# Seven products from an earlier pair in three feed-forward stages, with the third token sum in PSUM banks of its own

**Profile.** The page is one execution under the profiler, slowest core; times in us unless marked ns, Lnnn a source line. Parts: engine busy times, 40 slices in busy tenths (PEclk is TensorE's granted clock), DMA queues, the critical chain, the costliest instruction groups (busy, mean ns, idle before and its releaser), DMA issues. The chain is left out here.

```text
span 2115.9 us, 36255 instructions
## 1 busy us (share of the span) xinstructions
PE 2106.0 (100%) x12994; PEld 1855.3 (88%) x12994; DVE 1321.3 (62%) x1969; ACT 807.6 (38%) x1536; POOL 1552.0 (73%) x1392
## 2 busy tenths in 40 slices
PE   9999999999999999999999999999999999999998
PEld 7899988888888899998889998886878888999987
DVE  6876796685444577764387776456882546676533
ACT  5245312024223355541245552134362334555312
POOL 7778897667973778788778787785757557888864
PEclk9999999999999999999999999999999999999999
DMA  5333333223331233333233333332323212333322
GB/s 200 114 120 107 104 98 123 89 77 100 125 101 54 96 100 115 106 101 121 92 99 107 105 111 100 98 101 75 105 86 94 80 60 86 117 102 108 108 94 85
DMA packets 115416, 215.03 MB, mean 102 GB/s; under 512 B 12832, under 2 KB 14400, under 8 KB 115008
## 3 DMA queue, kind: packets, MB, share of 16 engines
q1 hardware_dynamic: 111024, 202.03, 29.7%
q10 hardware_dynamic: 4240, 10.99, 1.5%
HBM read 208.77 MB, written 4.19 MB: 101 GB/s over the span
## 5 line engine op out<-in xcount | busy, mean ns | idle before, releaser
L527 POOL TENSOR_TENSOR w_split<-w_raw,w_split 128x512 fp32r<-128x512 f32 x490 | 674.9, 1378 | 41.6 <-ACT w_split L1799 1.1
L603 PE MATMUL ps<-x,w_split 128*128 128x512 f32 (+1 forms) x1782 | 688.3, 386 | 0.6 <-DVE x L2087 0.3
L605 PE MATMUL ps<-x,w_split 128*128 128x512 f32 (+1 forms) x1782 | 680.2, 382 | 0.0
L604 PE MATMUL ps<-x,w_split 128*128 128x512 f32 (+1 forms) x1782 | 680.0, 382 | 0.0
L517 POOL TENSOR_SCALAR w_split<-w_raw 128x512 fp32r<-128x512 f32 x486 | 339.8, 699 | 353.8 <-PE ps L605 339.1
L813 PE MATMUL ps<-x,w_split 128*128 128x264 f32 (+1 forms) x1876 | 527.1, 281 | 0.4 <-DVE ps L2298 0.4
L815 PE MATMUL ps<-x,w_split 128*128 128x264 f32 (+1 forms) x1876 | 527.2, 281 | 0.0
L814 PE MATMUL ps<-x,w_split 128*128 128x264 f32 (+1 forms) x1876 | 525.5, 280 | 0.0
L603 PEld LDWEIGHTS ps<-x,w_split 128*128 128x128 f32 x1782 | 334.9, 188 | 75.7 <-issue 9.4
L604 PEld LDWEIGHTS ps<-x,w_split 128*128 128x128 f32 x1782 | 335.0, 188 | 65.1 <-issue 1.4
L605 PEld LDWEIGHTS ps<-x,w_split 128*128 128x128 f32 x1782 | 334.9, 188 | 64.8
(11 more groups left out here) (343 smaller groups left out, 2482.7 us busy)
## 6 DMA issues: line engine op xcount, KB each, us to landing
w_raw<-in_stream SPq DMA_DIRECT2D x758, 256.0 KB, 2.8
arena<-in_memT ACTq DMA_DIRECT2D x2, 1024.0 KB, 6.1
s_tables<-kv ACTq DMA_DIRECT2D x4, 512.0 KB, 4.3
arena<-s_tables ACTq DMA_DIRECT2D x4, 512.0 KB, 4.9
out<-h ACTq DMA_DIRECT2D x6, 256.0 KB, 2.4
h<-in_xT SPq DMA_DIRECT2D x4, 256.0 KB, 5.1
h<-in_xT SPq DMA_DIRECT2D x2, 512.0 KB, 6.4
w_raw<-in_stream SPq DMA_DIRECT2D x5, 128.0 KB, 5.3
```

The lines of the kernel that those rows point to most:

```text
L527: pool.tensor_tensor(lo, x, hi.bitcast(F32), ALU.subtract).then_inc(split_ready if half else S("half_split"), 1)
L603: pe.matmul(dst, wh, xh, start=start, stop=False)
L604: pe.matmul(dst, wh, xl, start=False, stop=False)
L605: return pe.matmul(dst, wl, xh, start=False, stop=stop)
```

**Old kernel.**

| | before |
|---|---|
| median of three runs | 2119.27 us |
| profiled execution, its own time | 2117.99 us |
| its span | 2115.9 us |
| granted TensorE clock, share of full speed | 0.999 |
| TensorE matmul busy | 2106.0 us (100%) |
| GpSimd busy | 1552.0 us (73%) |
| VectorE busy | 1321.3 us (62%) |
| ScalarE busy | 807.6 us (38%) |
| DMA, mean over the span | 102 GB/s |

**Task.**

```python
def rmsnorm(x, g):
    ...
    y = xf * lax.rsqrt(jnp.mean(xf * xf, axis=-1, keepdims=True) + EPS)
    ...

def swiglu(h, w_gate, w_up, w_down):
    return (jax.nn.silu(h @ w_gate) * (h @ w_up)) @ w_down
...
    for layer in range(DEPTH):
        h = h + 0.5 * swiglu(rmsnorm(h, ffn1_norm[layer]), ...)
        ...
        h = h + 0.5 * swiglu(rmsnorm(h, ffn2_norm[layer]), ...)
```

**Change tried.** In stages 1 and 3 the seven products begin at pair 2 (the third) in place of pair 3, and in stage 2 at pair 3 in place of pair 4. The third token sum S3 of these stages stands in banks 0 and 1. Its first operand is copied there behind the square root of the norm, whose matmuls are issued four steps earlier in the third block. T1 no longer waits for S3; the subtraction for S3 comes between T1 and T2. In stage 2 the memory's root moves from the start of the stage to its seventh pair, and uses `std` in place of `t3`.

```diff
-SEVEN = {0: 11, 1: 3, 2: 4, 3: 3}
+SEVEN = {0: 11, 1: 2, 2: 3, 3: 2}
...
-        token_sum = ps[:, 6:8, :].rearrange("p b (e t) -> p (b e) t", e=2)[:, :, 0:SECOND_T]
+        token_sum, third_sum = (ps[:, b:b + 2, :].rearrange("p b (e t) -> p (b e) t", e=2)[:, :, 0:SECOND_T]
+                                for b in (6, 0))
+        def sum_of(f, name):
+            return third_sum if f and name == "S3" else token_sum
...
                 if (f, p) == (2, SEVEN[2]):
-                    pool.wait_ge(S("w_sum"), 3 * seven_of(f, p) + 1)
+                    pool.wait_ge(S("mssq_done"), 2)
...
-                    mean_at = (2, 7) if n == 0 else (2, 4)
+                    mean_at = (2, 7) if n == 0 else (2, 0) if n in FFN_NORM else (2, 4)
...
-                    act.activation(held(f, name, 0), token_sum, ACT.Copy
+                    act.activation(held(f, name, 0), sum_of(f, name), ACT.Copy
...
-                def third_sum():
-                    act.wait_ge(S("s_lo"), 4 * seven_at(f) + 3)
-                    act.activation(token_sum, quarter_of(1, 1), ACT.Copy).then_inc(S("gained"), 1)
-                    sums_high(f, ("S3",))
+                def third_copy():
+                    if f == 0:
+                        act.wait_ge(S("s_lo"), 4 * seven_at(f) + 3)
+                    else:
+                        act.wait_ge(S("std_ready"), FFN_NORM[f] + 1)
+                    if f == 2:
+                        act.wait_ge(S("mstd"), 2)
+                    act.activation(sum_of(f, "S3"), quarter_of(1, 1), ACT.Copy).then_inc(S("gained"), 1)
...
                 if f:
                     sums_high(f, ("S4",))
+                    third_copy()
                 silu(0, 0)
-                if f:
-                    third_sum()
-                else:
+                if f == 0:
                     sums_high(f, ("S1",))
...
-                for name in ("B11", "T1", "T2", "B22"):
-                    high(at, name)
+                high(at, "B11")
+                high(at, "T1")
+                if f:
+                    sums_high(f, ("S3",))
+                high(at, "T2")
+                high(at, "B22")
...
                         if p == at:
-                            dve.wait_ge(S("s_lo"), 4 * seven_at(f) + 4)
+                            dve.wait_ge(S("s_lo"), 4 * seven_at(f) + (3 if f else 4))
...
                     else:
                         dve.wait_ge(*raw_sem(f, p, "B21"))
+                        if f and p == at:
+                            dve.wait_ge(S("s_lo"), 4 * seven_at(f) + 4)
...
                 gate(0, 0)
                 if f:
                     token_low(f, "S4")
-                    if f == 2:
-                        memory_root(1)
-                    token_add(f, "S3")
...
                     gate(p // 2, p % 2)
-                    if f and p == 1:
-                        token_low(f, "S3")
...
                 add(at, "T1")
-                add(at, "T2")
-                low(at, "T1")
+                if f:
+                    token_add(f, "S3")
+                    low(at, "T1")
+                    add(at, "T2")
+                    token_low(f, "S3")
+                else:
+                    add(at, "T2")
+                    low(at, "T1")
                 add(at, "T4")
                 low(at, "T2")
                 gate((at - 1) // 2, (at - 1) % 2)
...
                     low(p, "T4")
+                    if (f, p) == (2, at + 3):
+                        memory_root(1)
```

More of the change, by code:

```diff
@@ L1653, in seven @@
                     if f == 0 and p in SUMS_AT:
-                        third_sum() if SUMS_AT[p] == "S3" else sums_high(f, (SUMS_AT[p],))
-                for name in ("B11", "T1", "T2", "B22"):
-                    high(at, name)
+                        if SUMS_AT[p] == "S3":
+                            third_copy()
+                        sums_high(f, (SUMS_AT[p],))
+                high(at, "B11")
[4 more added lines that the diff above has]
+                high(at, "B22")
                 silu((at - 1) // 2, (at - 1) % 2)
@@ L1688, in memory @@
                 act.wait_ge(S("rstd_ready"), [1, 5][l])
-                act.activation((t3 if l else std)[:, 0:MEM], ps[:, 1, 0:MEM], ACT.Sqrt, bias=epsc[:, 0:1]
+                act.activation(std[:, 0:MEM], ps[:, 1, 0:MEM], ACT.Sqrt, bias=epsc[:, 0:1]
                                ).then_inc(S("mstd"), 1)
@@ L2156, in token_add @@
                     dve.wait_ge(S("s_lo"), 4 * n + i)
-                left, right = {"S1": (token_sum, quarter_of(2, 1)), "S2": (token_sum, quarter_of(1, 1)),
-                               "S4": (quarter_of(1, 2), token_sum), "S3": (token_sum, quarter_of(2, 1))}[name]
-                dve.tensor_tensor(token_sum, left, right, ALU.add if name == "S1" else ALU.subtract
+                total = sum_of(f, name)
+                left, right = {"S1": (total, quarter_of(2, 1)), "S2": (total, quarter_of(1, 1)),
+                               "S4": (quarter_of(1, 2), total), "S3": (total, quarter_of(2, 1))}[name]
+                dve.tensor_tensor(total, left, right, ALU.add if name == "S1" else ALU.subtract
                                   ).then_inc(S("s_sum"), 1)
@@ L2178, in token_low @@
                                     X[NORM_TO[n]][:, chunks, :, 0:LEAD].bitcast(F32))
-                dve.tensor_tensor(held(f, name, 1), token_sum,
+                dve.tensor_tensor(held(f, name, 1), sum_of(f, name),
                                   held(f, name, 0).bitcast(F32), ALU.subtract).then_inc(S("s_lo"), 1)
@@ L2429, in memory_root @@
                 dve.wait_ge(S("mstd"), l + 1)
-                chain(dve.reciprocal(std[:, MEM:T], (t3 if l else std)[:, 0:MEM]))
+                chain(dve.reciprocal(std[:, MEM:T], std[:, 0:MEM]))
             def memory(l):
```

**Outcome.** About level: a run takes 0.5% more time than it did.

The changed kernel takes 2130.16 us (median of five runs, 2129.59 to 2130.91) against 2119.27 us before (by then five runs, 2117.62 to 2121.02): 10.9 us slower, a ratio of 1.005 with a 95% interval of 1.004 to 1.0061.

A forecast was written before the change was run, and what follows sets the result against it. It took TensorE, busy in 100% of the 2115.9 us span, as the bound. Terms -2.9 + 2 x 2.0 + 0.5 summed to +1.6 us, no measurable change; it predicted 2120.5 us, between 2116.8 and 2123.8.

The forecast's parts named there:

- only about 2.9 us could be gained: TensorE's matmuls: three converted pairs at 9.90 us in place of 10.88 save 2.9 us, 0.14%, with no more on offer.
- T2's lower part would be late: Stages 1 and 3, first seven products: T2's lower part ready near 1788.2, wanted at 1786.44, some 1.8 us late.
- The four parts by which it was to come earlier: VectorE's chain to T2: 1.32 before the reciprocal, 1.07 third-sum copy, 2.26 second pair's gate, 0.95 filled waits; 5.7 us taken.
- 2.0 us of new waiting in stage 1 and in stage 3: TensorE's added waiting for late T2 and T3 in the first seven products, estimated at 2.0 us in each stage.
- "0.5 us" in stage 2: Stage 2 keeps one plain pair between and should lose 0.5 us, estimated from the same steps.
- about as late: T3, behind the second pair's gate and silu, was put about as late as T2's lower part, some 1.8 us.
- the strongest way to a slower kernel: Second seven pair: B12 load waits for T3's lower part; stages 1 and 3 lose 4 us each, near 2125 us; slower 0.13.

**Why the prediction was wrong.**

The main cause of the 10.9 us is the earlier start itself: TensorE comes to the first pair of seven products 11 us earlier in stages 1 to 3, but what feeds that pair moves up by much less, by 6.0 us in stage 1. With the start alone put back, the kernel took 2117.80 us. The feed runs over one operation, the silu of the pair before on ScalarE, which waits for VectorE. Behind it stand two paths of nearly the same length. One is the copies of C1 and C5, the results of the first two products, out of PSUM; the products with T2 and B22 are added onto the same places. The other runs from T3's parts to the load of B12, a raw weight block of the next pair, from this load over T1 of the next pair to VectorE's join of C22, a sum that the first pair's last product, T4's, needs. Taking away the first path alone gained nothing clear of the noise: with both copies ahead of the silu the kernel took 2129.64 us, and T4's product waited 1.76 us for the join. With the load of B12 then released by T3's formation in place of T3's lower part it took 2123.07 us. That release alone, with the copies left behind the silu, was not run.

Stage 1 gives the sizes. These two lines of the kernel before are the first product's start and the join of C22:

```profile
751.89 0.28 PE L813 MATMUL ps<-x,w_split 128*128 128x264 f32 x1
...
759.70 0.42 DVE L2298 TENSOR_TENSOR ps<-ps,sq 128x248 f32<-128x248 f32 x1
```

The join ended at 760.12 us before and at 754.14 after, 6.0 us earlier. The first product began at 751.89 before and at 740.67 after, 11.2 us earlier. T4's product is wanted 8.55 us behind the first one: at 760.44 before, 0.3 us after the join, and at 749.22 after, 4.9 us ahead of it. In the same way, from the spacing of the products before, T2's lower part was 1.9 us late after the change, T3's 2.3, the copy of C1 3.9 and that of C5 4.4. TensorE waited 3.46 us for the copy of C1, ran on at half clock, and came to T4's product 0.8 us behind the join; the pair took 15.61 us in place of 9.91.

- That only about 2.9 us could be gained was right: pairs without a wait kept their 9.9 us after the change, and plain pairs their 10.9.
- That T2's lower part would be late was right, and its size too. In stage 3 it was forecast at 1788.2 in the time of the kernel before; it ended at 1795.28 in a trace that runs 6.97 us later there, so at 1788.3. (The four parts by which it was to come earlier, 1.32, 1.07, 2.26 and 0.95, add up to 5.6 and not to the 5.7 that was taken; and 1.6 us above 2119.27 is 2120.9, not 2120.5. Neither matters here.) With the copies moved and the load released earlier, T2's product still began 1.9 us late in stage 1.
- The step that failed is the one behind it: taking that lateness for the whole loss, "2.0 us of new waiting in stage 1 and in stage 3" and "0.5 us" in stage 2. The first pair of seven products measured 5.7, 3.9 and 6.8 us over its 9.9 in stages 1, 2 and 3. The prediction followed the weight operands T2 and T3 (T3 as "about as late", which was right) and put everything else that the products need at nothing in its sum: the copies of C1 and C5 behind the silu, and the join of C22 behind the load of B12. Those were the latest of all. Three pairs then lose 16.4 us where 4.5 were counted.
- As the strongest way to a slower kernel the prediction named the load of B12 that waits for T3's lower part, with waits in the second pair, 4 us each in stages 1 and 3, and a time near 2125 us. The link was right. But it struck in the first pair already, since the join stands behind the next pair's T1 in VectorE's order; the second pairs of stages 1 and 3 took 9.9 us, without a wait.
- Nothing was said of the clock. It fell to half for some 3.4 us in stages 1 and 2 and 6.8 us in stage 3 behind the waits. Yet 18 filling matmuls that kept it at full speed brought the kernel only to 2129.51 us: TensorE then reached the join of C22 earlier and waited for it.

What remains open: with both copies and the high parts of T3 and B21 ahead of the silu the kernel still takes 2124.43 us. T2's product waits 1.36 us for T2's lower part and T4's 1.06 us for the join in stage 1. An order in which the join comes ahead of the next pair's T1, the earlier release of the load together with T3 ahead of the silu, and the earlier start with the old arrangement of the token sums were not tried.

**What to carry to other kernels.**

When a busy engine is made to arrive earlier, set its shift against that of each chain that feeds it, up to the last product of the first round and into the next round's loads; the lateness of the first operands, here 1.9 us, says nothing of the last, here 4.9. In engines that work in order, look at what stands behind an operation that waits: a copy or a high part there is held up though it needs nothing from it. Tie a buffer's reload to the buffer's last reader and not to a later step that happens to imply it; here that one wait was worth 6.6 us, once the copies were out of the way.

**What the runs showed of the hardware.**

A drop of the granted clock need not cost what its matmuls lose. In stage 1 the slow matmuls (some 3.4 us at half clock) and full-speed ones behind a filled wait both ended the second pair 25.54 us after the first product, since the next wait took up the difference; in stage 3, with some 6.8 us at half clock, filling the wait took 1.0 us off (26.60 to 25.58). And the first idle time in a trace is not always the limit: with one copy moved ahead, a 3.46 us wait came down to 1.37 us, the next product waited 1.97 us, the half clock lasted longer, and the time stayed at 2130.39 us.
